# One weight subtraction on VectorE moved from before the last convolution taps into the wait of the convolution's norm

## What was changed

In the pass of the last chunk (m = 7), `split(U_CIN + m + AHEAD)` is `split(9)`: VectorE makes the lower part of unit 9, the second of the output projection. It stood between the gating of chunk 7 and the tap matrices of chunk 6. Now it stands behind the convolution's last work on VectorE, in front of the norm. ScalarE's half of the same unit stays where it was.

```diff
             last.then_inc(group_free, 1)
             v.wait_ge(group_free, m + 1)
-            if m == DC - 1:
-                split(U_CIN + m + AHEAD)
             if m == 1:
...
         distance(0, (DC - 2, DC - 1))
         V.tensor_copy(u_new[:].rearrange("p c (s t) -> p c s t", s=DEC_B), u_s[:, :, :, HIST:]).then_inc(ln_ready, 1)
+        split(U_CIN + DC - 1 + AHEAD)
 
         def layer_norm(n, out, split_x=True):
```

## The computation

```python
def conv_mixer(x, past, w_in, b_in, w_dw, b_dw, g_ln, b_ln, w_out):
    h = x @ w_in + b_in
    u = h[..., :D_CONV] * jax.nn.sigmoid(h[..., D_CONV:])
    ...
    conv = lax.conv_general_dilated(buf, w_dw[:, None, :].astype(u.dtype), window_strides=(1,), padding='VALID',
                                    dimension_numbers=('NWC', 'WIO', 'NWC'), feature_group_count=D_CONV) + b_dw
    y = jax.nn.silu(layer_norm(conv, g_ln, b_ln)) @ w_out
```

## Where the time went without the edit

| what | value |
|---|---|
| time, median of 3 runs | 1702.05 us (1701.83 to 1706.26) |
| profiled execution: time, span | 1705.33 us, 1703.7 us |
| busy: PE, DVE, ACT | 1614.9, 1024.4, 752.9 us |
| busy share of the 16 DMA engines, 112 to 116 us | 0.91, at 228 GB/s |
| the same, 116 to 120 us | 0.81, at 190 GB/s |
| granted TensorE clock, 107 to 112, 112 to 116, 116 to 120, 120 to 124 us | 1.00, 0.75, 0.82, 1.00 |

### Its profile

The page is one execution under the profiler, slowest core; times in us unless marked ns, Lnnn a source line. Parts: engine busy times, 40 slices in busy tenths (PEclk is TensorE's granted clock), DMA queues, the critical chain, the costliest instruction groups (busy, mean ns, idle before and its releaser), DMA issues.

```text
span 1703.7 us, 27596 instructions
## 1 busy us (share of the span) xinstructions
PE 1614.9 (95%) x10689; PEld 1221.1 (72%) x10689; DVE 1024.4 (60%) x1314; ACT 752.9 (44%) x834; POOL 141.1 (8%) x247
## 2 busy tenths in 40 slices
PE   9999999999999999999899989797899999999997
PEld 6768999999966666864445535464788888888785
DVE  4568766647745554662223312231788888888897
ACT  4115444434543223241213212221777777777675
POOL 1222000000023450020000000000000000000300
PEclk9999999999999999979999999887999999999998
DMA  9869655444232450079999999999999999999992
GB/s 237 237 150 304 173 161 153 136 140 148 78 111 63 129 151 2 2 284 378 397 393 403 401 404 403 403 403 396 411 402 365 393 376 357 400 371 362 393 393 99
DMA packets 232253, 466.84 MB, mean 274 GB/s; under 512 B 25205, under 2 KB 121620, under 8 KB 232129
## 3 DMA queue, kind: packets, MB, share of 16 engines
q1 hardware_dynamic: 217246, 426.81, 69.1%
q0 software_dynamic: 11744, 31.62, 6.1%
q10 hardware_dynamic: 3155, 6.93, 1.2%
HBM read 445.78 MB, written 19.99 MB: 273 GB/s over the span
## 4 chain that ended last, share of the span: by engine, by line
PE 80%; DMA 8%; DVE 5%; issue 3%; ACT 3%; POOL 0%; SPq 0%; ACTq 0%; DVEq 0%; POOLq 0%
PE ps L2897 10%; PE ps L3053 9%; PE ps L3054 8%; PE ps L3055 8%; PE ps L2299 7%; PE ps L2301 7%; PE ps L2300 7%; DMA raw<-in_moe_w_gu 4%; PE ps L2890 3%; DMA raw<-in_moe_w_down 3%; PE ps L2891 2%; PE ps L2892 2%; PE ps L2713 2%; PE ps L2676 2%; PE ps L2752 2%
## 5 line engine op out<-in xcount | busy, mean ns | idle before, releaser
L2150 DVE TENSOR_TENSOR w_lo<-raw,w_hi 128x2048 fp32r<-128x2048 f32 x168 | 383.9, 2291 | 66.1 <-ACT w_hi L1356 65.2
L1356 ACT ACTIVATE w_hi<-raw 128x2048 fp32r<-128x2048 f32 x168 | 322.3, 1919 | 132.9 <-PE ps L3055 118.7
L2156 DVE TENSOR_TENSOR w_lo<-raw,w_hi 128x2048 fp32r<-128x2048 f32 x42 | 96.3, 2292 | 225.7 <-ACT w_hi L1363 225.7
L2299 PE MATMUL ps<-x_hi,w_hi 128*128 128x306 f32 (+1 forms) x656 | 201.9, 308 | 1.2 <-DVE x_lo L1626 0.6
L2301 PE MATMUL ps<-x_lo,w_hi 128*128 128x306 f32 (+1 forms) x656 | 199.1, 303 | 0.0
L2300 PE MATMUL ps<-x_hi,w_lo 128*128 128x306 f32 (+1 forms) x656 | 198.8, 303 | 0.0
L3053 PE MATMUL ps<-w_hi,g_hi 128*128 128x512 f32 x448 | 177.0, 395 | 6.4 <-DVE w_lo L2150 6.3
L3054 PE MATMUL ps<-w_lo,g_hi 128*128 128x512 f32 x448 | 175.5, 392 | 0.0
L3055 PE MATMUL ps<-w_hi,g_lo 128*128 128x512 f32 x448 | 175.2, 391 | 0.0
L2897 PE MATMUL ps<-raw,g_s 128*32 128x128 f32 (+3 forms) x1920 | 161.9, 380 | 8.9 <-DMA raw<-in_moe_w_gu 8.9
L1491 DVE TENSOR_TENSOR w_lo<-raw,w_hi 128x2048 fp32r<-128x2048 f32 (+4 forms) x129 | 135.4, 1096 | 55.0 <-ACT w_hi L1069 54.6
(11 more groups left out here) (503 smaller groups left out, 2561.4 us busy)
## 6 DMA issues: line engine op xcount, KB each, us to landing
raw<-in_moe_w_gu SPq DMA_DIRECT2D x224, 1024.0 KB, 9.6
raw<-in_moe_w_down SPq DMA_DIRECT2D x112, 1024.0 KB, 9.4
raw<-in_ffn_w_gu SPq DMA_DIRECT2D x44, 512.0 KB, 5.1
raw<-in_conv_w_in SPq DMA_DIRECT2D x16, 512.0 KB, 8.5
raw<-in_ffn_w_down SPq DMA_DIRECT2D x16, 512.0 KB, 4.4
kvn<-in_cache_ckv POOLq DMA_DIRECT2D x64, 128.0 KB, 3.5
kvn<-in_cache_ckv SPq DMA_DIRECT2D x64, 128.0 KB, 2.9
rows_in<-zrow POOLq DMA_DIRECT2D x13, 512.0 KB, 10.4
```

What stands on the lines that cost most here:

```text
L1356: nc.scalar.activation(w_hi[:, u % SPLIT], raw[:, u % RAW], ACT.Copy).then_inc(hi_done, 1)
L2150: V.tensor_tensor(w_lo[:, u % SPLIT], raw[:, u % RAW], w_hi[:, u % SPLIT].bitcast(F32), ALU.subtract).then_inc(lo_done, 1)
L2156: V.tensor_tensor(w_lo[:, n % F_SPLIT], first_raw(k), w_hi[:, n % F_SPLIT].bitcast(F32), ALU.subtract).then_inc(lo_done, 1)
L2299: nc.tensor.matmul(out, hi, xh, start=start, stop=False, skip_group_check=True)
```

## Expected

No engine was taken as busy throughout the convolution; its chain runs through the transfer into `u4`. With VectorE binding at 125.9, the gain was about 3.5 us, taken as 3.0 for a slower transfer: 1699.0 us, range 1696.5 to 1703.0.

## Measured

New time over old: 0.9973, so close to no change.

The kernel took 1696.7 us (median of 20 runs), beside 1702.33 us for the kernel before: a ratio of 0.9973, with a 95% interval of 0.9964 to 0.9983. That is 4.6 us less by the ratio, 2.9 to 6.1 us by its interval; the two medians alone lie 5.6 us apart.

The account below looks back on a forecast made before the run.

Parts of the forecast that it names:

- The main cause: Convolution, last chunk: the freed 1 MB load shares DMA engines with the critical transfer, 6.9 us from last issue against 2.8.
- earlier tap matrices gain nothing alone: Convolution: taps of chunk 6 can follow chunk 5 directly, at about 110.6, gaining nothing alone as last taps await the transfer.
- The size of the transfer: Shifted rows into `u4`: with the load behind the norm, landing at 116.0, 4.1 us earlier, as the quickest transfer's 2.8 us.
- which engine ends last: Ahead of the norm: VectorE, ending at 125.9, now binds, rather than TensorE at 125.3.
- VectorE's term: Ahead of the norm: VectorE ends its copy at 127.0 - 3.4 = 123.6 and the moved subtraction at 125.9.
- TensorE's: Last taps and norm sums: TensorE would release the norm at 129.37 - 4.1 = 125.3.
- the ceiling of 3.6 us: VectorE's two idle stretches around the convolution's end together, 0.21% of the time; over 0.3% either way needs something outside.
- The way to the other side: Last taps: transfer no earlier, TensorE idle 114.5 to 120.15, lower clock, 5.56 instead of 3.88 us; 1.7 us slower, 1703.8.

## Looking back

### Why the prediction was right, and which term of its sum was off

**The main cause.** The subtraction frees a weight buffer, and with that starts a load of 1 MB. Before, that load ran beside the transfer that the last convolution taps wait for (GpSimd's four shifted copies of the last chunk); the change moved it behind them. From its first issue to the last taps the transfer took 8.84 us before and 5.31 us after, 3.53 us less. The stretch from the gating of the last chunk to the norm's first VectorE operation went from 21.98 to 18.68 us, 3.30 us less: the first issue came 0.22 us later after the gating, and the rest of the stretch was the same within 0.02 us. With the load alone held back, and VectorE's order as before, the transfer took at most 5.67 us and the stretch 20.22 us, 1.76 us less. So VectorE's order did not make the transfer slow. With a load of the same size put back beside the transfer, the changed kernel's transfer took 8.77 us and its stretch 24.21 us, though 0.38 MB of a store of ScalarE's fell in there too. "DMA: Bandwidth & Descriptors" of the Trainium skill (Issuing engines are not separate DMA queues) says that transfers started by the scalar, sync and GpSimd engines run on the same 16 DMA engines and interleave. The runs agree: the load came from SyncE's queue and the transfer from GpSimd's, and the latter took 3.5 us longer beside it.

**That earlier tap matrices gain nothing alone**, because the last taps wait for the transfer, held, and more than that: with only the tap matrices of the last chunk but one moved ahead of the subtraction, the stretch was 24.08 us, 2.10 us longer than before. Once the load is out of the way the order does count: with the load held back and the old order, the sums of the norm waited 1.04 us for VectorE. The 2.29 us of the subtraction and the 1.21 us of waiting that the change takes out are then worth the remaining 3.30 - 1.76 = 1.54 us.

**The size of the transfer and which engine ends last** were off. The prediction took the quickest transfer, 2.8 us from its last issue, let the last taps start at 116.0 us and TensorE release the norm at 125.3 us, and let VectorE bind it with the end of the moved subtraction at 125.9 us, for a gain of 3.5 us, cut to 3.0 us for a slower transfer. From its last issue (109.2) to the last taps (112.64) the transfer took 3.4 us. On the clock of the trace before, 4.20 us later, the last taps started at 116.84, the subtraction ended at 125.89, and the norm started at 126.07 us. So VectorE's term was right; TensorE's was 0.8 us too early, 0.6 us of it by the transfer and 0.2 us by a later issue. TensorE still ends last, by 0.18 us, and the subtraction is hidden entirely.

**The total.** The forecast was 1699.0 us, within 1696.5 to 1703.0, and the time was 1696.7 us, just inside the lower end. The measured gain is 4.6 us (2.9 to 6.1). The stretch's 3.30 us lies within that, and so does the ceiling of 3.6 us that the prediction took from VectorE's two idle stretches. The mechanism gives 3.30 us; that a total further off still fell into the range is in part luck. The two profiled executions differ far more, by 1703.7 - 1691.0 = 12.7 us of span. Of that, 4.20 us were there before the last gating (107.39 against 103.19), ahead of all that the change moves; in the first 60 us the granted clock was 0.91 in the trace before and 1.00 in the one after. A VectorE copy far behind the stretch shows that the gain is handed on whole. Before:

```profile
L1782 DVE COPY bcol<-ps x1: 153/153/153, 433.6 to 433.6; 128x2 f32<-128x2 f32 x1
```

After:

```profile
L1781 DVE COPY bcol<-ps x1: 155/155/155, 426.1 to 426.1; 128x2 f32<-128x2 f32 x1
```

The 7.5 us between them are the 4.2 us of the start and the 3.3 us of the stretch. The other 5.2 us of span came later; single runs of the changed kernel lie between 1692.67 and 1703.18 us, and the traced one is the quickest of them. Whether the change gives anything beyond the 3.30 us isn't settled. One thing in the traces leaves it open: the last gating started at 103.19 and 104.04 us in the two traced kernels with the subtraction moved behind the convolution, and at 106.04 to 107.39 us in the three with it ahead of the last taps. With one trace of each, that may be chance.

**The way to the other side** that the prediction named was a transfer as late as before and the last taps at the lower clock, for a loss of 1.7 us. Both kernels that made the tap matrices early and kept a load beside the transfer showed it: TensorE idled 5.9 us, and the last taps took 5.92 and 6.07 us in place of 3.88. The loss in the stretch was 2.1 and 2.2 us, since the 5.56 us that the prediction took as the price were those of taps at a mean clock of 0.69, and these ran at 0.65 and 0.63.

### What to carry to other kernels

An operation that frees a buffer also starts the load that waits for it: before moving it, ask which transfer that load will meet. Time a critical transfer with and without neighbours, by what the DMA engines moved between its issue and its landing. Making the operands of a step early is worth nothing while another input of it is late, and can cost time if it turns two short gaps of TensorE into one long one.

### What was not expected of the hardware

A load of 1 MB stretched a transfer of 0.6 MB from 5.3 to 8.8 us. The busy shares of 0.91 and 0.81 that stretches of four microseconds give for the trace before look as if the DMA engines had time left. But these stretches take in its quiet start and end: 0.52 from 112 to 113 us, 0.03 from 119 to 120. From 114 to 118 us the share was 1.18 (it adds up the times of the packets, so it can be above 1), at 295 GB/s:

```profile
114.00:118.00 4.00, 4.00 (x48) 2.45 (x42) 3.93 (x7) 0.25 (x1) 0.00 (x0) 0.57 1.18 295
```

By this share the DMA engines had no time left while the two overlapped, though they moved less than the 403 GB/s that the same trace shows from 900 to 1100 us, at a share of 1.03.

TensorE's clock did not answer to the gap alone. After a gap of 2.33 us the taps of chunk 6 took 5.56 us in the kernel before. After a gap of the same 2.33 us, in the same place, they took 3.87 us in the kernel with only the load held back, and after a gap of 2.57 us the last taps took 3.87 us in the changed kernel. In gaps of 5.90 and 5.92 us the clock fell in both runs that had them. "TensorE: Matmul & The Clock Gate" of the Trainium skill (What's actually happening) says that the throttled clock is the default and that activity releases it; the falls in the long gaps agree, and the two outcomes after 2.33 us stay open.
